# GpSimd squares for five norms, new pacing, fewer TensorE taps, new order of the first loads and a split last projection

## What was changed

For the first norm of tiles 2 and 3 and the final norm of tiles 0, 1 and 2, GpSimd squares and adds up the eight channel chunks in f32 in the two scratch tiles of the pooling, and one matmul against ones is left of eight; these norms have a queue of their own. TensorE does 5 and 8 convolution taps instead of 8 and 11 in tiles 0 and 3, and VectorE the others. The estimate of free VectorE time has new constants. At the start the norm queue empties faster, and x of the second and third sub-tile is requested when the weights before it have landed. In the last tile the second sub-tile of the last down projection, with its final norm, is done as two parts of 256 tokens. The reloads of x wait in the new queue.

```diff
@@ -30,6 +30,8 @@
 X_FIRST = {2: 0, 4: 1, 6: 2}
+LAST_PARTS = {2: (512, 256), 3: (768, 256)}
+LAST_SUBS = (0, 2, 3)
 PRECAST = (0, 2)
@@ -40,8 +42,8 @@
 NLT = 2
-NTAP = 11
-PE_TAPS = (8, 0, 0, NTAP)
+NTAP = 8
+PE_TAPS = (5, 0, 0, NTAP)
@@ -54,12 +56,19 @@
 def cols(j, s):
+    if s >= len(WIDTHS[j]):
+        return LAST_PARTS[s]
     c0 = sum(WIDTHS[j][:s])
     return range(len(WIDTHS[j]))
+
+
+def sub_of(j, s):
+
+    return s if s < len(WIDTHS[j]) else len(WIDTHS[j]) - 1
@@ -106,8 +115,8 @@
-def dve_us(n):
-    return n / 960.0 + 0.157
+def dve_us(n, start=0.157):
+    return n / 960.0 + start
...
@@ -160,7 +170,7 @@
         st = item[0]
-        if st.kind == "sq":
+        if st.kind == "sq" or (st.kind == "gsq" and st.a["c"] == KC - 1):
             st.a["q"] = self.nsq
@@ -201,8 +211,8 @@
-        self.credit = min(self.credit + 0.93 * units * n / 2400.0 - dve, 3.0)
-        for q in (self.norms, self.lns, self.pools):
+        self.credit = min(self.credit + 0.98 * units * n / 2375.0 - dve, 3.0)
+        for q in (self.norms, self.lns, self.pools, self.slow):
             self.tick_queue(q)
@@ -216,7 +226,7 @@
         elif st.kind == "conv":
-            self.credit -= dve_us(TILE_W[st.j])
+            self.credit -= dve_us(TILE_W[st.j], 0.21)
         elif st.kind == "diag":
@@ -225,7 +235,7 @@
             st = self.fill[0]
-            if st.kind == "conv" and self.credit < dve_us(TILE_W[st.j]):
+            if st.kind == "conv" and self.credit < dve_us(TILE_W[st.j], 0.21):
                 return
@@ -277,9 +287,19 @@
+    def slow_squares(self, f, j, s):
+
+        while self.pools.items:
+            self.force_one(self.pools)
+        q = self.slow
+        for c in range(KC):
+            q.push(Step("gsq", j, s, {"f": f, "c": c}), 1)
+        q.push(Step("nst", j, s, {"f": f, "g": True}), 2)
+        q.push(Step("rstd", j, s, {"f": f}))
+
     def apply(self, f, j, s, need=None):
-        q = self.norms
+        q = self.slow if self.is_slow(f, j) else self.norms
         for k in range(KC):
@@ -287,6 +307,9 @@
+    def is_slow(self, f, j):
+        return (f == "ffn1" and j > 1) or (f == "fin" and j < NTILE - 1)
+
     def whole_norm(self, f, j, s):
@@ -294,7 +317,7 @@
         n = cols(j, s)[1]
-        self.force(self.norms, ("h", j, s, f, KC - 1))
+        self.force(self.slow if self.is_slow(f, j) else self.norms, ("h", j, s, f, KC - 1))
         self.add("up", j, s, f=f, half=half, wg=wg, wu=wu, fi=fi, fl=fl, u1=self.use(), u2=self.use(), t=self.ntmp)
@@ -308,6 +331,12 @@
             after = "mix" if f == "ffn1" else "fin"
+            if self.is_slow(after, j):
+                if dc == KC - 1:
+                    self.slow_squares(after, j, s)
+                    self.apply(after, j, s)
+                self.pe(FCH, n, dve_us(n))
+                return
             if behind and dc >= behind:
@@ -337,12 +366,14 @@
+        self.norms.rate = KC
         a = [self.gu("ffn1", 0, g, 1, False) for g in (0, 1)]
         self.ups("ffn1", 0, 0, a + b, (2,))
+        self.norms.rate = 3
         for g in (3, 5, 7, 9):
@@ -372,11 +403,14 @@
             self.ups(f, j, 1, [self.gu(f, 1, g, n)])
+            if g == 2 and f == "ffn2" and j + 2 < NTILE:
+                for s in subs(j + 2):
+                    self.slow_squares("ffn1", j + 2, s)
         if late is not None:
             w = [self.dn(f, 1, 0), self.dn(f, 1, 1)]
-            for s in subs(j):
+            for s in LAST_SUBS:
                 for dc in range(KC):
@@ -444,6 +478,8 @@
         self.force(self.norms, ("h", j, s, "mix", KC - 1))
+        while self.slow.items:
+            self.force_one(self.slow)
         if self.pools.items:
...
@@ -516,16 +552,14 @@
                 for s in subs(j + 2):
-                    self.whole_norm("ffn1", j + 2, s)
+                    self.apply("ffn1", j + 2, s)
             if j == NTILE - 1:
         if j + 1 < NTILE and X_HOME[j + 1] != X_LATE[j + 1]:
-            last = len(WIDTHS[j]) - 1
-            self.force(self.norms, ("store", j, last, "fin", None))
             for s in subs(j + 1):
-                self.add("reload", j + 1, s)
+                self.slow.push(Step("reload", j + 1, s, {}))
...
@@ -673,7 +708,16 @@
     norm_of = {st.a["nid"]: st for st in steps if st.kind == "rstd"}
-    sq_of = {(st.j, st.s, st.a["f"], st.a["c"]): st.a["q"] for st in steps if st.kind == "sq"}
+    sq_of = {(st.j, st.s, st.a["f"], st.a["c"]): st.a["q"] for st in steps if st.kind in ("sq", "gsq") and "q" in st.a}
+    gsq_before, phist_before, g_last, ph_last = {}, {}, None, None
+    for st in steps:
+        if st.kind == "gsq":
+            phist_before[(st.a["f"], st.j, st.s, st.a["c"])] = (g_last, ph_last)
+            g_last = (st.a["f"], st.j, st.s, st.a["c"])
+        elif st.kind == "phist":
+            ph_last = (st.j, st.s)
+        elif st.kind == "pool":
+            gsq_before[(st.j, st.s, st.a["c"])] = g_last
     diag_of = {(st.j, st.a["c"]): st.a["d"] for st in steps if st.kind == "diag"}
@@ -759,7 +803,7 @@
                 w = [weight_in(z) for z in a["w"]]
-                pe.wait_ge(s_ac, at("ac", (a["f"], j, s, a["half"])))
+                pe.wait_ge(s_ac, at("ac", (a["f"], j, sub_of(j, s), a["half"])))
                 ds = slice(a["dl"] * 128, a["dl"] * 128 + 128)
@@ -783,6 +827,12 @@
                 bank_free(a["u"])
+                if "g" in a:
+                    q = sq_of[(j, s, a["f"], KC - 1)]
+                    pe.wait_ge(s_gq, at("gq", (a["f"], j, s, KC - 1)))
+                    pe.matmul(bank(a["u"])[:, 0:n], lhsT=ones[:], rhs=sqb[q % NSQ][:, 0:n], start=True, stop=True
+                              ).then_inc(s_st, mark("st", q, ("norm", j, s, a["f"])))
+                    continue
                 for c in range(KC):
@@ -998,7 +1048,7 @@
                     if a["half"] == 1:
-                        dve.wait_ge(s_rs, at("rs", (f, j, s, c, 0)))
+                        dve.wait_ge(s_rs, at("rs", (f, j, sub_of(j, s), c, 0)))
                     elif f == "ffn1":
@@ -1026,6 +1076,8 @@
                     dve.wait_ge(s_setup, at("setup", "p0"))
+                if gsq_before[(j, s, g)] is not None:
+                    dve.wait_ge(s_gq, at("gq", gsq_before[(j, s, g)]))
                 if j:
@@ -1139,6 +1191,29 @@
                 pool.dma_start(out=tile(w), in_=src).then_inc(s_wcast[w % NSLOT], 16)
+            elif k == "gsq":
+                c, f = a["c"], a["f"]
+                c0, n = cols(j, s)
+                xs = x_at(f, j)[:, c, c0:c0 + n]
+                total, square = psc[0][:, 0:n], psc[1][:, 0:n]
+                if f == "ffn1":
+                    x_in(pool, j, s)
+                else:
+                    pool.wait_ge(s_rs, at("rs", ("ffn2", j, s, c)))
+                g_prev, ph_prev = phist_before[(f, j, s, c)]
+                if g_prev is not None:
+                    pool.wait_ge(s_gq, at("gq", g_prev))
+                if c == 0:
+                    pool.wait_ge(s_ph, at("ph", ph_prev))
+                    pool.tensor_tensor(out=total, in0=xs, in1=xs, op=ALU.mult).then_inc(s_gq, mark("gq", (f, j, s, c)))
+                else:
+                    pool.tensor_tensor(out=square, in0=xs, in1=xs, op=ALU.mult
+                                       ).then_inc(s_gq, mark("gq", (f, j, s, c, "square")))
+                    pool.wait_ge(s_gq, at("gq", (f, j, s, c, "square")))
+                    if c == KC - 1:
+                        pool.wait_ge(s_st, at("st", a["q"] - NSQ))
+                    pool.tensor_tensor(out=total if c < KC - 1 else sqb[a["q"] % NSQ][:, 0:n], in0=total, in1=square,
+                                       op=ALU.add).then_inc(s_gq, mark("gq", (f, j, s, c)))
             elif k == "fold":
@@ -1183,6 +1258,9 @@
             c0, n = cols(0, s)
+            if s:
+                for w in (2 * s - 2, 2 * s - 1):
+                    sp.wait_ge(s_wcast[w], 16)
             for c in range(0, KC, KC // NX0):
...
@@ -1214,7 +1292,7 @@
             sp.wait_ge(s_out[s], 16 * KC * stores(NTILE - 2, s))
-        sp.wait_ge(s_last, 16 * KC * len(WIDTHS[-1]))
+        sp.wait_ge(s_last, 16 * KC * len(LAST_SUBS))
```

More of the change, by code:

```diff
@@ L121, in __init__ @@
         self.pools = Queue(1)
+        self.slow = Queue(2)
         self.fill = []
@@ L506, in build @@
         self.ffn2(3)
-        self.force(self.norms, ("store", 3, 1, "fin", None))
+        self.force(self.norms, ("store", 3, LAST_SUBS[-1], "fin", None))
         self.place_weights()
@@ L635, in emit @@
     s_dg = sem("s_diag")
+    s_gq = sem("s_gpsimd_square")
     s_id = sem("s_ident_dma")
@@ L1208, in sync @@
                 sp.dma_start(out=tile(w), in_=copy_d[it.copy]).then_inc(s_wload[w % NSLOT], 16)
-        for s in subs(NTILE - 1):
+        for s in LAST_SUBS:
             c0, n = cols(NTILE - 1, s)
```

## What the kernel has to compute

```python
x = x + 0.5 * swiglu(rmsnorm(x, ffn1_norm), ffn1_w_gate, ffn1_w_up, ffn1_w_down)
proj = rmsnorm(x, mix_norm) @ w_in            # 1024 -> a 512 | g 512 | p 512
u = a * sigmoid(g)
u = causal_depthwise_conv(u, conv_dw, width=31) + conv_dw_b
conv_out = silu(layernorm(u)) @ conv_pw
pool_out = per_group((trailing_mean(p, 2 | 4 | 8 | 16) - p) @ pool_w) * pool_scale
x = x + concat(conv_out, pool_out) @ w_out
x = x + 0.5 * swiglu(rmsnorm(x, ffn2_norm), ffn2_w_gate, ffn2_w_up, ffn2_w_down)
y = rmsnorm(x, final_norm)                    # d_model 1024, d_ff 2816
# rmsnorm: x * rsqrt(mean(x * x) + 1e-6) * g; swiglu: (silu(h @ gate) * (h @ up)) @ down
```

## The kernel as it stood

| what | us |
|---|---|
| three timed runs | 2338.15, 2382.56, 2571.72 (median 2382.56) |
| profiled execution, its own time | 2337.92 |
| profiled execution, span of the slowest core | 2336.4 (all cores 2331.2 to 2336.4) |
| TensorE matmul busy | 2262.2 (97%) |
| VectorE busy | 1325.7 (57%) |
| ScalarE busy | 616.0 (26%) |
| GpSimd busy | 166.9 (7%) |
| mean granted TensorE clock, core 0 | 0.989 |

### One profiled run, no edit

The page is one execution under the profiler, slowest core; times in us unless marked ns, Lnnn a source line. Parts: engine busy times, 40 slices in busy tenths (PEclk is TensorE's granted clock), DMA queues, the critical chain, the costliest instruction groups (busy, mean ns, idle before and its releaser), DMA issues.

```text
span 2336.4 us, 34443 instructions; the slowest of 8 cores (2331.2 to 2336.4 us)
## 1 busy us (share of the span) xinstructions
PE 2262.2 (97%) x11528; PEld 1124.9 (48%) x11528; DVE 1325.7 (57%) x1795; ACT 616.0 (26%) x1099; POOL 166.9 (7%) x255
## 2 busy tenths in 40 slices
PE   4999989999899999999999999999999999999997
PEld 2666654444446666444444444444444444444443
DVE  2222466786668887642257888652245878552223
ACT  3211253113721014331231112342132201432012
POOL 1121101100001211200010000200000000000000
PEclk9999999999999999999999999999999999999998
DMA  7989755822356794822372222642222122234223
GB/s 121 169 139 222 147 104 114 149 84 75 123 109 122 133 225 108 215 62 72 100 193 73 68 81 68 155 138 73 77 72 64 56 76 73 77 95 112 87 68 73
DMA packets 145497, 255.48 MB, mean 109 GB/s; under 512 B 24240, under 2 KB 91184, under 8 KB 145328
## 3 DMA queue, kind: packets, MB, share of 16 engines
q0 software_dynamic: 93104, 87.94, 23.9%
q1 hardware_dynamic: 51936, 165.24, 23.0%
q10 hardware_dynamic: 288, 0.10, 0.0%
HBM read 234.06 MB, written 65.08 MB: 128 GB/s over the span
## 4 chain that ended last, share of the span: by engine, by line
PE 94%; DVE 2%; ACT 1%; DMA 1%; issue 1%; DVEq 0%; SPq 0%; ACTq 0%; POOLq 0%
PE bank L743 91%; PE bank L789 2%; DVE hT L966 1%; DMA wr<-ffn_w_gate 1%; PE bank L797 1%; DMA x<-xT 0%; ACT sq L840 0%; DVE psc L1035 0%; DVE x L975 0%; ACT rst L852 0%; DVE ub L1016 0%; ACT tmpf L870 0%; ACT L900 0%; ACT L852 0%; ACT rst L855 0%
## 5 line engine op out<-in xcount | busy, mean ns | idle before, releaser
L743 PE MATMUL bank<-hT,wr 128*128 128x512 bf16 (+1 forms) x7200 | 1423.9, 359 | 33.1 <-DVE hT L966 21.4
L743 PEld LDWEIGHTS bank<-hT,wr 128*128 128x128 bf16 x7200 | 703.4, 98 | 746.8 <-issue 54.0
L743 PE MATMUL bank<-actT,wr 128*128 128x512 bf16 (+1 forms) x3168 | 618.2, 356 | 0.0
L986 DVE TENSOR_TENSOR actT<-bank,tmpf 128x512 bf16<-128x512 f32 (+1 forms) x396 | 251.5, 635 | 558.6 <-PE bank L743 510.5
L867 ACT ACTIVATE tmpf<-bank 128x512 f32<-128x512 f32 (+1 forms) x396 | 218.0, 551 | 1179.0 <-PE bank L743 1174.1
L1069 DVE SCALAR_TENSOR_TENSOR cacc<-ub,vecs_sb,cacc 128x1024 f32<-128x1024 bf16 (+1 forms) x412 | 515.5, 1281 | 0.0
L743 PEld LDWEIGHTS bank<-actT,wr 128*128 128x128 bf16 x3168 | 308.0, 97 | 304.8
L1006 DVE SCALAR_TENSOR_TENSOR x<-bank,x 128x512 f32<-128x512 f32 (+1 forms) x288 | 181.9, 633 | 258.4 <-PE bank L743 258.2
L840 ACT ACTIVATE sq<-x 128x512 bf16<-128x512 f32 (+1 forms) x288 | 150.8, 576 | 171.3 <-DVE x L1006 120.8
L966 DVE SCALAR_TENSOR_TENSOR hT<-x,vecs_sb,rst 128x512 bf16<-128x512 f32 (+1 forms) x216 | 136.6, 690 | 20.1 <-ACT rst L855 17.2
L1176 POOL DMA_DIRECT2D outT<-x x56 | 30.2, 544 | 939.9 <-DVE x L975 938.2
(11 more groups left out here) (68 smaller groups left out, 629.8 us busy)
## 6 DMA issues: line engine op xcount, KB each, us to landing
wr<-wc_ffn_g SPq DMA_DIRECT2D x60, 512.0 KB, 5.1
wr<-wc_ffn_u SPq DMA_DIRECT2D x60, 512.0 KB, 5.3
wr<-wc_ffn_d SPq DMA_DIRECT2D x48, 512.0 KB, 4.1
x<-xT POOLq DMA_DIRECT2D x48, 256.0 KB, 19.4
wr<-ffn_w_gate POOLq DMA_DIRECT2D x19, 512.0 KB, 11.6
wr<-ffn_w_up POOLq DMA_DIRECT2D x19, 512.0 KB, 12.4
wc_ffn_g<-wr SPq DMA_DIRECT2D x18, 512.0 KB, 7.1
wc_ffn_u<-wr SPq DMA_DIRECT2D x18, 512.0 KB, 7.2
```

Of the source, the lines that this page charges most:

```text
L743: ins = pe.matmul(bank(u)[:, 0:n], lhsT=l, rhs=r, start=(i == 0), stop=(i == len(pairs) - 1))
L986: dve.tensor_tensor(out=actT[:, a["fl"], sl], in0=bank(a["u2"])[:, 0:n], in1=tmpf[a["t"] % NTMP][:, 0:n], op=ALU.mult).then_inc(s_ac, mark ...
```

## Timing with the edit

New time over old: 0.9973, so close to no change.

The changed kernel takes 2332.71 us (median; 2330.84 to 2333.96) against 2339.35 us of the kernel before on the same chip (2337.90 to 2339.74): ratio 0.9973, interval [0.9964, 0.9983]. The prediction was 2314 us, a gain of 24 us; 6.6 us came. Its span is 2331.4 us.

What follows compares the result with a forecast made beforehand. The prediction took TensorE to bound the kernel, its in-order stream filling nearly the whole span. Sum: 2338 - 15.2 (norms) - 10.5 (taps) - 4 (start) - 2.5 (end) + 8 (waits) = 2314 us, range 2292 to 2350.

Steps and rivals of the forecast that it cites:

- I give back 8 us for waits: Whole kernel: 8 us added back because GpSimd's operations have no priced row, GpSimd also issues weight casts, and VectorE is paced more closely.
- one downward projection, 2.4 us: Norms on GpSimd: one downward projection, eleven matmuls of about 0.218 us, is the time for two operations on 512 floats.
- The way to a slower kernel: GpSimd slows VectorE's convolution or comes late; TensorE waits about 6 us in eleven sub-tiles, 66 us: about 2372 us; chance 0.06.
- The norms' 15.2 us: Five norms, eleven sub-tiles, each keeping one sum matmul of eight: 12.1 us and 3.1 us saved on TensorE, 15.2 us.
- The taps' 10.5 us: Convolution: three taps of four channel blocks leave TensorE, 10.5 us saved, returning as 24 VectorE operations, 31 us.
- The start's 4 us: First 40 us: TensorE waits 4.94 us for the second weight behind x; with DMA full, new order saves an estimated 4 us.
- The end's 2.5 us: Last scaling: 256 columns nearly halve its 5.39 us and shorten the norm before, less something for narrow matmuls: 2.5 us saved.

## Afterwards

### Why the prediction got the direction but not the size

The forecast was 24 us saved, 2314 us. Measured were 6.6 us, 2332.7 us (ratio 0.9973 [0.9964, 0.9983]): inside the range and on the faster side, but under a third of the size. The failed step is the sentence "I give back 8 us for waits". By stages 39.7 us were given back, 24.2 us of them where TensorE stood for two of GpSimd's sums.

**The main cause of the small gain is where TensorE had to wait for GpSimd's squares.** With the five norms put back on ScalarE and everything else of the change kept, the kernel took 2322.9 us, 9.8 us less than the changed one. GpSimd's squares and additions for tile 2 were placed among projections of 2.4 us, while a pair of its operations, a square and an addition, took 3.9 us there. TensorE, which works through its stream in order, reached the sums too early and waited 9.5 and 10.8 us; with the slower granted clock behind each wait the stage lost 24.2 us. Moving only these two sums behind the last upward projection took the kernel to 2316.3 us, 16.4 us less than the changed one and 6.6 us less than with the norms on ScalarE, with the same GpSimd work.

**Why a pair took 3.9 us.** The prediction said that no row prices the pair and set one downward projection, 2.4 us, against it. On cores 1 and 5 a square of 512 f32 that met none of VectorE's operations on two SBUF operands took 1.06 us and an addition 1.29 us, together 2.35 us, and such pairs followed each other every 2.6 us: the 2.4 us were nearly right for an idle neighbour. Beside VectorE's convolution they took 1.84 and 2.07 us, a pair every 4.2 us, and the convolution's taps went from 1.28 to 1.82 us, the scalings of the normalised input from 0.75 to 1.60 us. VectorE's product of the projections, which reads one operand from PSUM, kept its 0.69 us under the same overlap. The Trainium skill's page SBUF — State Buffer, section Who interferes with whom, says that a VectorE instruction with two SBUF inputs contends with a GpSimd instruction that reads SBUF, and that one with at most one SBUF input, outside the 2-port performance modes, does not; on who contends, the trace agrees by these numbers. The Trainium skill's page GPSIMD Engine Reference, section 3.1, gives about 2.6 cycles per element for a two-operand operation, an estimate of 1.11 us for 512 at 1.2 GHz; the measured 1.06 and 1.29 us lie around it.

**The way to a slower kernel** that the prediction named was GpSimd slowing VectorE's convolution, or coming late itself, at 6 us for each of eleven sub-tiles. Both halves are real but not spread over eleven. GpSimd came late at the two sub-tiles of tile 2, the 24.2 us above. Its slowing of VectorE cost 7.2 us at the start of tile 1's second feed-forward part: GpSimd, which has no wait that ties it to the walk's order, began tile 3's squares more than 100 us ahead of their place, beside VectorE's scalings. Holding them back until the scalings were done removed 6 us of waits there, and as much came back among the taps (2334 us). TensorE waited for none of the other norms' sums, but GpSimd's squares for tile 2's final norm fell on tile 3's layer norm and, together with the later taps, cost 2.7 us.

**The norms' 15.2 us** were sized rightly as matmul time (14 sums less in the stage behind tile 3's output projection made it 3.0 us shorter), and short as a whole: around the end of the second feed-forward parts of tiles 0 and 1 the changed kernel wins 11.4 and 12.1 us, with 3.2 and 4.0 us of waits for ScalarE's squares in it, which the prediction did not count. This hid part of the loss.

**The taps' 10.5 us** arrived in the time as 2.5 us at most. With the taps and pacing of before, and the rest of the change kept, the kernel took 2332.8 us, the same; on two cores the trace's end differs by 2.5 us. The prediction had seen that the layer norm would end later, near the output projection, and did not price it. In tile 0 TensorE was 3.1 us further at the output projection for the moved taps and then lost 8.3 us up to the middle of the second feed-forward part, where the kernel with the taps of before loses none: 3.9 us are longer waits, 1.9 of them for ScalarE's squares, and most of the rest is a lower granted clock (0.79 and not 0.89 in the 30 us that begin the output projection). In tile 3 the taps gave 5.2 us, of which 2.7 us came back before its output projection.

**The start's 4 us** were 9.3 us. With x requested all at once again and the rest kept, the kernel took 2341.2 us. The prediction read the full DMA share of the first 40 us as "only moves some of it", but the order decides which matmuls can run while the rest is loading, and the stretch after it got better as well: on one core TensorE's busy time from 40 to 80 us went from 35.9 to 37.9 us, with the granted clock at 0.99 and not 0.83.

**The end's 2.5 us** came to 3.4 us between the last down projections and the end; no run takes this edit out alone.

Put together by stages on two cores, the change gained 45.5 us (9.3 at the start, 3.3 up to tile 0's output projection, 11.4 and 12.1 around the two norms, 6.0 in the stages not named here, the 2.7 lost before tile 3's output projection already taken off, and 3.4 at the end) where 32 were forecast, and gave back 39.7 us (8.3 behind tile 0's convolution, 24.2 and 7.2 through GpSimd) where 8 were.

### What to carry to other kernels

Work moved to an idle engine is priced twice: its own duration beside the neighbour it will run against, and the slot in which its result is waited for; an in-order engine must meet the result late, not on average in time. A helper engine without a wait on the schedule runs ahead and lands wherever its inputs become ready, which can be the one place where its neighbour is on the critical path. Busy time taken from the bottleneck counts only if what it is moved to ends before its own deadline, here the layer norm before the output projection; and in a start limited by transfers, the order of the transfers is worth a look even at full bandwidth.

### What the hardware showed that was not expected

GpSimd and VectorE lengthen each other's operations while both run. Overlapped nearly throughout by VectorE's work on two SBUF operands, a GpSimd square of 512 f32 went from 1.06 to 1.43 us in the mean (1.84 us beside back-to-back taps) and an addition from 1.29 to 1.71 us (2.07); the taps went from 1.28 to 1.82 us. VectorE's products with one operand in PSUM stayed at 0.69 us. Whether one engine stands still while the other has its turn, or both run slower, these durations do not tell. After a wait of 9.5 us TensorE's granted clock averaged 0.61 over the following 8 us, much of them at the lower level of 1.2 GHz, and after one of 10.8 us it averaged 0.70 over 4 us. This is most of the 4 us by which the stage's loss of 24.2 us exceeds 20.3 us of waiting.
